# Operands in PSUM for VectorE's key chain and group norm, written-out mlp groups, and one sum matmul fewer per attention head

## What was changed

Three parts.

1. Rounds. ScalarE writes the three exponentials, the sigmoid `a` and the two square roots into PSUM banks 0 to 5 rather than into SBUF, and VectorE's key chain and group norm read and write these banks. The key norm (max, reciprocal, multiply) of round i + 1 moves into the end of round i, between the group norm's centring and its reciprocal. The group norm's scale and offset of the variance go into ScalarE's square root, so that VectorE's step for it is gone. A small fourth exponential keeps the chunk ends in SBUF.
2. Mlp. The loop over groups becomes a Python loop, which writes out all four groups for each engine.
3. Attention. VectorE adds the two halves of the squares, and the sum over partitions is one matmul instead of two.

```diff
         def attn_a_sum(pe, i):
-            pe.wait_ge(A.sem, A.at("sqo", i))
-            for d in range(2):
-                ins = mm(ps[:, 2, 0:NT], c("ones"), fa["sqo"][:, d, :], start=(d == 0), stop=(d == 1))
-            ins.then_inc(T.sem, T.step("osum"))
+            pe.wait_ge(V.sem, V.at("sqs", i))
+            mm(ps[:, 2, 0:NT], c("ones"), fa["sqo"][:, 0, :])\
+                .then_inc(T.sem, T.step("osum"))
...
+                dve.wait_ge(A.sem, A.at("sqo", i))
+                nc.vector.tensor_tensor(fa["sqo"][:, 0, :], fa["sqo"][:, 0, :], fa["sqo"][:, 1, :], ALU.add)\
+                    .then_inc(V.sem, V.step("sqs"))
...
             def decays(i):
                 act.wait_ge(V.sem, V.at("cb", i))
-                nc.scalar.activation(tmp["t1"], tmp["t1"], ACT.Exp, scale=-DECAY)\
+                nc.scalar.activation(ps[:, 0, :], tmp["t1"].rearrange(flat), ACT.Exp, scale=-DECAY)\
                     .then_inc(A.sem, A.step("ea"))
-                nc.scalar.activation(tmp["enc"], tmp["ec"], ACT.Exp, scale=DECAY)\
+                nc.scalar.activation(ps[:, 5, :], tmp["ec"].rearrange(flat), ACT.Exp, scale=-DECAY)\
+                    .then_inc(A.sem, A.step("ec"))
+                act.wait_ge(A.sem, A.at("g", i))
+                nc.scalar.activation(ps[:, 2, :], tmp["ec"].rearrange(flat), ACT.Exp, scale=DECAY)\
                     .then_inc(A.sem, A.step("enc"))
+                ends = tmp["ec"][:, :, CHUNK - 1:SEQ:CHUNK]
                 act.wait_ge(A.sem, A.at("enc", i))
-                nc.scalar.activation(tmp["ec"], tmp["ec"], ACT.Exp, scale=-DECAY)\
-                    .then_inc(A.sem, A.step("ec"))
+                nc.scalar.activation(ends, ends, ACT.Exp, scale=-DECAY)\
+                    .then_inc(A.sem, A.step("end"))
...
+            def key_norm(i):
+                dve.wait_ge(HA.sem, HA.at("nrm", i))
+                nc.vector.tensor_scalar(ps[:, 3, :], ps[:, 3, :], 1e-12, None, ALU.max)\
+                    .then_inc(SKN.sem, SKN.step("max"))
+                dve.wait_ge(SKN.sem, SKN.at("max", i))
+                nc.vector.reciprocal(ps[:, 3, :], ps[:, 3, :])\
+                    .then_inc(SKN.sem, SKN.step("rec"))
+                dve.wait_ge(SKN.sem, SKN.at("rec", i))
+                nc.vector.tensor_tensor(kk, kk, pair(3), ALU.mult)\
+                    .then_inc(SKN.sem, SKN.step("kkn"))
...
-                nc.vector.tensor_tensor(of(aq[:, :, 0:64]), blocks(kk), blocks(t1), ALU.mult)\
+                nc.vector.tensor_tensor(of(aq[:, :, 0:64]), blocks(kk), blocks(pair(0)), ALU.mult)\
                     .then_inc(V.sem, V.step("a"))
...
-                nc.vector.tensor_tensor(of(bx), blocks(kk), blocks(enc), ALU.mult)\
+                nc.vector.tensor_tensor(of(bx), blocks(kk), blocks(pair(2)), ALU.mult)\
                     .then_inc(V.sem, V.step("b"))
...
-                dve.wait_ge(T.sem, T.at("var", i))
-                nc.vector.tensor_scalar(t1, pair(4), 1.0 / 64, eps[:, 2:3], ALU.mult, ALU.add)\
-                    .then_inc(V.sem, V.step("gvar"))
+                if i < ROUNDS - 1:
+                    key_norm(i + 1)
                 dve.wait_ge(A.sem, A.at("root", i))
-                nc.vector.reciprocal(t1, t1)\
+                nc.vector.reciprocal(ps[:, 4, :], ps[:, 4, :])\
                     .then_inc(V.sem, V.step("grec"))
...
-                nc.vector.tensor_tensor(og[:, 8 + 2 * i:10 + 2 * i, 0:256], enc, g, ALU.mult)\
+                nc.vector.tensor_tensor(og[:, 8 + 2 * i:10 + 2 * i, 0:256], pair(5), g, ALU.mult)\
                     .then_inc(V.sem, V.step("gy"))
...
         def mlp_pe(pe):
...
-            repeat(pe, 4, body)
+            for i in range(4):
+                body(i)
```

More of the change, by code:

```diff
@@ L687, in build @@
                    t="scores vt wt pv osum",
-                   v="kcos kshuf ksin kadd qcos qshuf qsin qadd mx0 mx1 mxm nb v vm rr rl n0 w0 n1 w1 nm wm wTm "
+                   v="kcos kshuf ksin kadd qcos qshuf qsin qadd mx0 mx1 mxm nb v vm rr rl n0 w0 n1 w1 nm wm wTm sqs "
                      "var rstd o0 o1 og0 og1")
@@ L724, in attn_a_sum @@
         def attn_a_sum(pe, i):
-            A, T = SA["a"], SA["t"]
-            pe.wait_ge(A.sem, A.at("sqo", i))
-            for d in range(2):
-                ins = mm(ps[:, 2, 0:NT], c("ones"), fa["sqo"][:, d, :], start=(d == 0), stop=(d == 1))
-            ins.then_inc(T.sem, T.step("osum"))
+            T, V = SA["t"], SA["v"]
+            pe.wait_ge(V.sem, V.at("sqs", i))
+            mm(ps[:, 2, 0:NT], c("ones"), fa["sqo"][:, 0, :])\
+                .then_inc(T.sem, T.step("osum"))
         def attn_a_pe(pe):
@@ L1636, in build @@
         SW = phase("rwkv",
-                   a="w0 w1 a0 a1 g ea enc ec bT cT vT " + " ".join(f"t1_{b}" for b in lv)
+                   a="w0 w1 a0 a1 g ea ec enc end bT cT vT " + " ".join(f"t1_{b}" for b in lv)
                      + " " + " ".join(f"U{n}" for n in range(NCH)) + " sqy root",
@@ L1640, in build @@
                      + " " + " ".join(f"R{n} U{n} y{n}" for n in range(NCH)) + " mean var",
-                   v="cum cb max rec kkn am0 am1 k2 a q ka b c rk0 rk1 rkk LT BQ CA CQ bonus x0 x1 y0 y1 "
+                   v="cum cb am0 am1 k2 a q ka b c rk0 rk1 rkk LT BQ CA CQ bonus x0 x1 y0 y1 "
                      "M2 M4 X2 Y2 M8 X4 Y4 M16 X8 Y8 M32 X16 Y16 Y32 "
@@ L1644, in build @@
                                 for n in range(NCH))
-                     + " ys yc gvar grec gn gl0 gl1 gb gy")
+                     + " ys yc grec gn gl0 gl1 gb gy")
         SF = phase("fill", a="f0 f1 f2 f3 f4 g4 f5 f6 f7 f8 f9 f10 f11 f12 f13 f14 f15 g15")["a"]
@@ L1648, in build @@
         SHB = phase("first_half", t="b4 b15")["t"]
+        SKN = phase("key_norm", v="max rec kkn")["v"]
         SMA = phase("merge_a", v="prod sum")["v"]
@@ L1955, in head @@
                 act.wait_ge(HT.sem, HT.at("kk", i))
-                nc.scalar.activation(fr["CA"].rearrange(flat), ps[:, 3, :], ACT.Sqrt)\
+                nc.scalar.activation(ps[:, 3, :], ps[:, 3, :], ACT.Sqrt)\
                     .then_inc(HA.sem, HA.step("nrm"))
@@ L1967, in rwkv_act @@
                 for p_ in range(2):
-                    nc.scalar.activation(tmp["a"][:, p_, :], ps[:, 1, 256 * p_:256 * p_ + 256], ACT.Sigmoid,
-                                         bias=col(2 * i + p_, A0))\
+                    a_ = ps[:, 1, 256 * p_:256 * p_ + 256]
+                    nc.scalar.activation(a_, a_, ACT.Sigmoid, bias=col(2 * i + p_, A0))\
                         .then_inc(A.sem, A.step(f"a{p_}"))
@@ L2018, in rwkv_act @@
                     .then_inc(A.sem, A.step("sqy"))
-                act.wait_ge(V.sem, V.at("gvar", i))
-                nc.scalar.activation(tmp["t1"], tmp["t1"], ACT.Sqrt)\
+                act.wait_ge(T.sem, T.at("var", i))
+                nc.scalar.activation(ps[:, 4, :], ps[:, 4, :], ACT.Sqrt, bias=eps[:, 2:3], scale=1.0 / 64)\
                     .then_inc(A.sem, A.step("root"))
@@ L2033, in rwkv_dve @@
             flat = "p a b -> p (a b)"
-            r, k, v, kk, a, ec, enc, t1 = (tmp[n] for n in "r k v kk a ec enc t1".split())
-            t2 = fr["CA"].rearrange("p (a n) t -> p a (n t)", a=2)
+            r, k, v, kk, ec, enc, t1 = (tmp[n] for n in "r k v kk ec enc t1".split())
             g, bon = tmp["g"], tmp["bon"]
@@ L2068, in rwkv_dve @@
                     merge(dve, i - 1, SMB, 2, "g15")
[L2069 to L2077, removed]
+                if i == 0:
+                    key_norm(0)
@@ L2078, in rwkv_dve @@
                 dve.wait_ge(A.sem, A.at("a1", i))
                 for p_ in range(2):
-                    nc.vector.tensor_scalar(bon[:, p_, :], a[:, p_, :], -1.0, col(2 * i + p_, K_A), ALU.add, ALU.mult)\
+                    f = slice(256 * p_, 256 * p_ + 256)
+                    nc.vector.tensor_scalar(ps[:, 4, f], ps[:, 1, f], -1.0, col(2 * i + p_, K_A), ALU.add, ALU.mult)\
                         .then_inc(V.sem, V.step(f"am{p_}"))
                 dve.wait_ge(V.sem, V.at("am1", i))
-                nc.vector.scalar_tensor_tensor(out=k, in0=bon, scalar=1.0, in1=k, op0=ALU.add, op1=ALU.mult)\
+                nc.vector.scalar_tensor_tensor(out=k, in0=pair(4), scalar=1.0, in1=k, op0=ALU.add, op1=ALU.mult)\
@@ L2084, in rwkv_dve @@
                     .then_inc(V.sem, V.step("k2"))
+                dve.wait_ge(A.sem, A.at("ea", i))
+                dve.wait_ge(SKN.sem, SKN.at("kkn", i))
+                nc.vector.tensor_tensor(of(aq[:, :, 0:64]), blocks(kk), blocks(pair(0)), ALU.mult)\
+                    .then_inc(V.sem, V.step("a"))
                 dve.wait_ge(A.sem, A.at("ec", i))
-                dve.wait_ge(V.sem, V.at("k2", i))
-                nc.vector.tensor_tensor(of(aq[:, :, 0:64]), blocks(kk), blocks(t1), ALU.mult)\
-                    .then_inc(V.sem, V.step("a"))
@@ L2089, in rwkv_dve @@
-                nc.vector.tensor_tensor(of(aq[:, :, 64:128]), blocks(r), blocks(ec), ALU.mult)\
```

(44 more changed lines are left out.)

## The computation

```python
# attention: norm over the 256 values of a head
o = diff_attention(q, k, v, lam, cid)
o = rms_norm(o, subln_g) * (1.0 - lambda_init)
...
# rwkv7_time_mix: key norm, decay, group norm
w_log = -jax.nn.softplus(-(w0 + jnp.tanh(wd) @ w_up)) - 0.5
a = jax.nn.sigmoid(a0 + ad @ a_up)
kk_raw = k * k_k
k = k * (1 + (a - 1) * k_a)
kk = kk / jnp.maximum(jnp.sqrt(jnp.sum(kk * kk, axis=-1, keepdims=True)), 1e-12)
decay = jnp.exp(-jnp.exp(per_head(w_log)))
...
mean = jnp.mean(y, axis=-1, keepdims=True)
var = jnp.mean(jnp.square(y - mean), axis=-1, keepdims=True)
y = (y - mean) * lax.rsqrt(var + RWKV_GN_EPS) * ln_w + ln_b
y = y + jnp.sum(r_h * k_h * r_k, axis=-1, keepdims=True) * v_h
...
# mlp: relu(u @ up) squared, then @ down (2048 -> 8192 -> 2048), in four groups of 16 tiles up and 16 down
```

## Baseline

| what | before |
|---|---|
| time, median of 3 (lowest to highest) | 2762.57 us (2754.61 to 2762.95) |
| the profiled execution's own time, its span | 2759.24 us, 2757.2 us |
| TensorE busy (matmul) | 2646.7 us, 96% |
| GpSimd, ScalarE, VectorE busy | 69%, 44%, 39% |
| instructions profiled | 57648 |
| rounds, 1300 to 1800 us: TensorE busy | 490.8 of 500 us |
| mlp, 2050 to 2757 us: TensorE busy | 673.9 of 707 us |
| VectorE, 128 x 512 multiply all in SBUF (L2095), mean | 2786 ns |
| VectorE, 128 x 512 subtract with an operand in PSUM (L2065), mean | 686 ns |
| VectorE, key norm: max, reciprocal, multiply (L2070, L2073, L2076), means | 2417, 3352, 2033 ns |
| VectorE, 128 x 256 multiply all in SBUF, mlp (L2361), mean | 1605 ns |

### One profiled run, no edit

One profiled execution on the slowest core, in us unless ns is written; L12 is line 12 of the kernel. 1 busy time (PEld: TensorE's weight loads), 2 busy tenths in 40 slices (PEclk: granted clock), 3 DMA queues, 4 the chain that ended last, 5 costly groups with the idle time before them and its releaser, 6 DMA issues.

```text
span 2757.2 us, 57648 instructions
## 1 busy us (share of the span) xinstructions
PE 2646.7 (96%) x23874; PEld 2561.1 (93%) x23874; DVE 1079.5 (39%) x1382; ACT 1206.0 (44%) x1431; POOL 1898.1 (69%) x786
## 2 busy tenths in 40 slices
PE   6999999998999999999999999999799999999996
PEld 5999999898998999999998999999699999999996
DVE  3444444236665232145656474350431230220312
ACT  3444444464666645353434352433343343343432
POOL 3766776675665886575656564787388888788784
PEclk8999999999999999899999999999899999999998
DMA  4544555454444665453434443566266666566563
GB/s 165 157 144 149 149 157 154 134 166 129 138 146 123 187 198 165 123 166 116 143 110 144 115 139 111 152 194 196 77 185 190 184 189 186 160 187 190 167 186 107
DMA packets 120027, 425.70 MB, mean 154 GB/s; under 512 B 12672, under 2 KB 18944, under 8 KB 119552
## 3 DMA queue, kind: packets, MB, share of 16 engines
q1 hardware_dynamic: 115104, 416.54, 51.0%
q10 hardware_dynamic: 4704, 5.77, 0.7%
HBM read 418.07 MB, written 4.19 MB: 153 GB/s over the span
## 4 chain that ended last, share of the span: by engine, by line
PE 34%; issue 33%; POOL 31%; DVE 1%; POOLq 1%; ACT 0%; DVEq 0%; ACTq 0%
POOL wl L2485 31%; PE ps L227 10%; PE ps L218 10%; PE ps L220 10%; PE ps L272 1%; DVE og L376 1%; PE ps L2253 1%; PE ps L2248 1%; PE ps L2246 1%; POOLq L2488 0%; DVE xT L368 0%; DVE hl L2281 0%; DVE arena L362 0%; ACT wh L199 0%; DVE hl L304 0%
## 5 line engine op out<-in xcount | busy, mean ns | idle before, releaser
L2485 POOL TENSOR_TENSOR wl<-raw,wh 128x1024 fp32r<-128x1024 f32 x782 | 1897.9, 2449 | 824.9 <-ACT wh L199 824.1
L199 ACT ACTIVATE wh<-raw 128x2048 fp32r<-128x2048 f32 x391 | 748.0, 1913 | 675.5 <-PE ps L227 399.3
L218 PE MATMUL ps<-hh,wh 128*128 128x256 f32 (+1 forms) x3184 | 795.2, 288 | 41.8 <-DVE hl L304 26.7
L220 PE MATMUL ps<-hl,wh 128*128 128x256 f32 (+1 forms) x3184 | 790.7, 287 | 0.0
L218 PEld LDWEIGHTS ps<-hh,wh 128*128 128x128 f32 x3184 | 608.9, 191 | 49.3 <-issue 31.2
L220 PEld LDWEIGHTS ps<-hl,wh 128*128 128x128 f32 x3184 | 610.1, 192 | 0.0
L227 PE MATMUL ps<-hh,wl 128*128 128x256 f32 (+1 forms) x3184 | 418.4, 284 | 0.7 <-POOL wl L2485 0.7
L227 PEld LDWEIGHTS ps<-hh,wl 128*128 128x128 f32 x3184 | 399.7, 190 | 0.9 <-POOL wl L2485 0.9
L218 PE MATMUL ps<-gh,wh 128*128 128x256 f32 x1264 | 301.4, 280 | 0.0
L220 PE MATMUL ps<-gl,wh 128*128 128x256 f32 x1264 | 301.0, 280 | 0.0
L218 PEld LDWEIGHTS ps<-gh,wh 128*128 128x128 f32 x1264 | 237.8, 188 | 0.4 <-issue 0.2
(11 more groups left out here) (373 smaller groups left out, 3116.1 us busy)
## 6 DMA issues: line engine op xcount, KB each, us to landing
raw<-weights SPq DMA_DIRECT2D x782, 512.0 KB, 3.6
xT<-tokens SPq DMA_DIRECT2D x1, 2176.0 KB, 8.8
spill<-xT ACTq DMA_DIRECT2D x1, 2048.0 KB, 13.9
xT<-spill ACTq DMA_DIRECT2D x1, 2048.0 KB, 9.1
out<-xT SPq DMA_DIRECT2D x1, 2048.0 KB, 7.5
C<-consts SPq DMA_DIRECT2D x1, 2000.0 KB, 11.9
arena<-lora ACTq DMA_DIRECT2D x4, 384.0 KB, 3.2
P<-params SPq DMA_DIRECT2D x1, 125.0 KB, 12.9
```

What stands on the lines that cost most here:

```text
L199: nc.scalar.activation(wh[:, m % 2, :, :].rearrange("p a b -> p (a b)"), raw[:, 2 * (m % 2):2 * (m % 2) + 2, :, :].rearrange("p a b c -> p ...
L218: nc.tensor.matmul(acc[0:m, 0:n], wh[:, slot, kt, 0:m], rh[:, kt, 0:n], start=(kt == kts[0]), stop=False)
L220: nc.tensor.matmul(acc[0:m, 0:n], wh[:, slot, kt, 0:m], rl[:, kt, 0:n], start=False, stop=False)
L2485: nc.gpsimd.tensor_tensor(wl[:, s // 2, h, :], raw[:, s, :, :], wh[:, s // 2, h, :].bitcast(F32), ALU.subtract)\
```

## Timing with the edit

Change in run time: -1.2%.

The changed kernel takes 2730.72 us (median of 4, 2720.45 to 2733.25), the kernel before 2762.76 us in the same comparison (median of 4, 2754.61 to 2764.64). The ratio is 0.9883, 95% interval 0.9851 to 0.9915: 32 us less.

What follows compares the result with a forecast made beforehand. TensorE, busy 96% of the span, was taken to bound the kernel. Mlp 13.6, rounds 5.5 and attention 3 us sum to about 22 us, so 2762.6 becomes 2740 us, 8 in 10 between 2730 and 2752.

Steps and rivals of the forecast that it cites:

- the three mechanisms: Mlp without TensorE's backward jumps, 13.6 us; rounds with a shorter VectorE chain, 5.5 us; attention with one sum matmul fewer, 3 us.
- Mlp, 13.6 us expected: Mlp's loop: TensorE's two holes for "issue" are backward jumps; written out, the groups have none, minus 13.6 us.
- The strongest rival: Mlp's holes are code fetches, met again written out; attention's add comes 1 us late per head: about 2772 us; slower 0.03.
- Rounds, 5.5 us expected: Rounds: waits behind ScalarE's gates (3.9 us) and the bonus product (1.6 us) can be won, minus 5.5 us.
- the small waits: Rounds: TensorE's smaller waits beside the two largest; with them the gain is perhaps 7 us instead of 5.5 us.
- The step that the chain only has to lose its lateness: Rounds: VectorE's chain shortens by over 15 us a round, but only TensorE's waits can be won, 5.5 us.
- The path of the gate's waits: Rounds: 3.9 us behind ScalarE's gates, taken as an end of VectorE's long chain at a round's start.
- Attention, 3 us expected: Attention: dropping one of two sum matmuls gives 4.3 us; the add, 1.2 us of room, may take 1.5: minus 3 us.

## Review

### Why the prediction was right, and where its sizes were off

The forecast was 2740 us (2730 to 2752), faster with a chance of 0.88; measured were 2730.72 us against 2762.76 us. The direction and the three mechanisms hold, but for the path of one wait in the rounds. The sum, 22 us for a measured 32 us, was short in two terms and long in one, and 3.9 us came from a place that it did not name. The time lies 0.7 us above the lower end of the range: that it lies inside is luck as much as reckoning.

**The main cause** of the 32 us is two things, and each was shown alone. TensorE's two backward jumps in mlp cost 14.5 us: with mlp's groups written out on TensorE alone, and everything else as before, both holes disappeared and the kernel took 0.9944 (0.9923 to 0.9964) of the time of before. TensorE's waits in the rounds, most of them behind VectorE's key chain and behind a sigmoid on ScalarE, cost 11.8 us: with the rounds' part alone the kernel took 0.9944 (0.9922 to 0.9966), and with only the operands of the chain and the group norm moved into PSUM, the key norm in its old place, the trace lost 9.7 us in the rounds and every wait behind the chain.

**Mlp, 13.6 us expected, 14.5 us measured.** The prediction took TensorE's two stops in mlp for the loop's backward jumps, and counted the matmuls that were missing in slices of 10 us, rather than the 10.7 us of recorded waits. That was right: behind each hole the granted clock was 0.5, the level of 1.2 GHz, with matmuls 0.21 us apart instead of 0.12, and the count holds that as well. Most of the rest is the slice behind the first hole, which had 82 matmuls at a granted clock of 0.94 and was left out.

The Trainium skill, Runtime: NRT & Kernel Launch, section Instruction fetch mechanics, says that a taken branch whose target is not within the fetched pages stalls until the page has come. The trace agrees: TensorE stood still for 6.4 and 4.4 us here, and its branch took 3.94 and 3.56 us, where its branches in other places took 0.07 to 0.09 us. Packets of 16 KB on an instruction queue, 11 to 18 us apart elsewhere in mlp, came at the first jump 1.6 and 6.3 us after the branch began. At all twelve jumps of the six traces with the loop the branch ended 1.4 to 1.5 us after the first packet had landed, and the matmuls began 0.9 to 1.5 us after the second.

**The strongest rival** was that the holes are fetches of code, and that the code written out would meet them again elsewhere. Its first half fits the packets just told. Its second half fell: the changed kernel's list of waits has no row for issue at all, so straight code was fetched in time.

**Rounds, 5.5 us expected (7 with the small waits), 11.8 us measured.** This is the term that was mis-sized. The prediction took the two largest waits of the list as the whole: 3.9 us behind ScalarE's gate (a sigmoid that empties a bank of PSUM) and 1.6 us behind the bonus product at the chain's end. Before had 9.4 us of recorded waits on TensorE there (with 1.0, 1.0, 0.7, 0.6 and 0.6 us more), of which 0.6 us stayed, and at each of the others the matmuls moved by more than the record: in one round 1.36 us beside a recorded 1.20 us at the gate, 0.43 us beside 0.36 us at an operand of the chain, and 0.36 us beside 0.20 us behind GpSimd. These steps make up 10.4 us.

The step that the chain only has to lose its lateness was right, and it explains which part mattered. The chain came some 0.3 to 0.8 us late, so a few microseconds off it are enough: the early key norm alone, in SBUF, took the waits behind the chain from 3.6 to 0.6 us. But with SBUF operands the chain's length hangs on when GpSimd is at work. In the traces of four kernels whose chain is the same (before, and with the variance step, mlp on TensorE or the attention part edited) these waits were 3.6, 7.6, 7.8 and 1.5 us, and the rounds became 4.6 us shorter or up to 4.3 us longer. So how much there is to win in the rounds is in part chance; how far it differs between executions of one kernel is not shown. With the operands in PSUM they were zero, in each of three traces.

The path of the gate's waits was another than the prediction had, which called them an end of VectorE's chain. In before ScalarE reached the gate only behind a weight tile, for whose load it stood still 3.4 to 3.6 us in each of three rounds. The load was issued 0.2 us after GpSimd had finished with the buffer, and the traces give two reasons why GpSimd was late. ScalarE's weight tile ahead of it came after the group norm's square root, and with only VectorE's variance step dropped it came 1.0 us earlier. GpSimd's operations were also longer beside VectorE's: 2578 ns in the mean of the rounds, and 2490 ns with the operands in PSUM. So the gate's waits fell from 3.9 to 2.2 us when only the variance step was dropped, to 1.4 us when only the operands were moved, and to zero with the rounds' whole part.

The Trainium skill, SBUF — State Buffer, section SBUF: two separate sides, says that VectorE, when it reads two SBUF operands or runs in a 2-port performance mode, and GpSimd lock one pair of ports against each other for a whole instruction (with two SBUF operands it names only a GpSimd operation that reads SBUF, as here, where GpSimd reads the weight tiles). The trace agrees: a product of 128 x 512 took 2.8 to 2.9 us all in SBUF with GpSimd at work, 0.69 us all in SBUF in a pause of GpSimd, and 0.68 us with an operand in PSUM and GpSimd at work. A copy of 64 x 32 elements took 2.33 us beside GpSimd and 0.17 us without it. A reciprocal of 128 x 512 took 3.35 us in SBUF and 3.37 us in PSUM, so it gained nothing.

**Attention, 3 us expected, 0.9 us measured.** The prediction gave the new add of the squares' halves 1.2 us of room and said that it might take 1.5 us. It took 1.29 us in most heads, so TensorE's weight load waited 3.1 us over eight heads and its matmul 1.2 us in the last, and a head became 0.17 us shorter instead of the half of 1.08 us.

**Not foreseen at all:** 3.9 us in front of the second layer's first query tile, where TensorE waited 4.8 instead of 9.1 us in the trace (0.4 us of the difference was lost again near by). That wait shrank in both traces with the attention part (7.0 us with it alone) and in none of the six without it. The attention part moved VectorE's copies against GpSimd's operations; that it will do so in every execution is not shown.

The parts do not add up. Alone the mlp loop on TensorE, the rounds and attention measured 0.9944, 0.9944 and 0.9945, some 15 us each and 46 us in sum, where the whole change gives 32 us. With the squares added alone the kernel won 13 us by the medians, and in its trace attention gave only 0.9 us: the holes in mlp shrank from 10.7 to 5.6 us and the rounds' waits fell with them, and both are things that the other two parts remove anyway.

### What to carry to other kernels

On the engine that is the bottleneck, write out a loop if the profile shows a wait for "issue" at its start, and price the hole by the matmuls missing in equal slices, which includes the lower clock behind it. Where VectorE works beside a busy GpSimd, put one operand of a chain's products in PSUM: a product then took 0.68 to 0.69 us with GpSimd at work as well as in its pauses. A part measured alone can win or lose some microseconds in stages that it does not touch, so read the gain from the stage, by the shift of equal instructions, and not from the time alone.

### What was not expected of the hardware

- A backward jump on TensorE cost 4.2 to 6.4 us of standing still in five traces, and 2.7 to 3.0 us, in two pieces each, in one kernel whose earlier TensorE code was shorter by one small matmul a head. At each jump the branch took 3.4 to 3.9 us, and TensorE went on only after a packet of 16 KB on an instruction queue had landed.
- A stretch of about 17 to 21 us at a granted clock of 0.5, beginning near 1136 us, where TensorE runs small fp32 matmuls, stood in seven of eight traces. In the eighth it was missing, and that execution was 10 to 13 us shorter than the others of the same kernel.
- VectorE's copy of 64 x 32 elements took 0.17 or 2.33 us, the longer time with GpSimd at work. Its product of 128 x 512 elements, all in SBUF, took 0.69 or 2.81 us in the same way.
